# Projection weights in 4096-byte rows through all five ring slots, with the first piece, the forget columns and the own rows handled apart

## The edit

- The weights of keys and values are an input of their own, `w_kv`, with rows of 1024 floats (4096 bytes); before, the eight forget columns stood behind them in rows of 1032 floats. The forget columns of all slices come as one small input `w_f`, and VectorE splits them in three instructions for all `k` together.
- `w_raw` is gone; all five slots are one `ring` of 4096-byte rows. Slices 0 to 7 of the weights take the slots 0, 1, 2, 3, 0, 1, 2, 0, where before they took 0, 1, 2 in turn. Slot 4 holds the first load of tile 1 of x (`xr1`), and the own rows `xo` have a place behind the ring.
- Slice 0 is loaded in two parts, columns 0 to 319 and then, behind the first part of tile 0, the others.
- In the queue the own rows come behind slice 5 (before: behind slice 3), the squares and masks behind the second `load_xt`, and the third `load_xt` stands ahead of block item 2.
- The squares of the own rows are folded by VectorE, behind `w_lower(5)`, not by GpSimd; TensorE sums them behind slice 5 instead of 3. `own_norm` runs in one piece, behind `w_lower(7)`.
- ScalarE's `tok(1)` (squares and root for tile 1) moves from before `square_a(0)` to behind `take_vf(0)`, and `load_xt(2)` still waits for it. VectorE's order follows.

```diff
@@ -75,11 +75,13 @@
 QUAD = 32
 MASKS = P + NS + P
 K_NEW_IN = 6
-RAW = 3
-SLOTS = RAW + 2
-
-
-def build(nc, x_tiles, x_rows, x_own, w_kvf, w_blocks, w_outs, small, squares, masks,
+SLOTS = 5
+FIRST_SLOT = 3
+W_SLOTS = [0, 1, 2, 3, 0, 1, 2, 0]
+W_COLS = KD * P
+
+
+def build(nc, x_tiles, x_rows, x_own, w_kv, w_f, w_blocks, w_outs, small, squares, masks,
           cached_lf, y_t, k_own, v_own, lf_own, k_new, v_new, lf_new, last_u):
     ctx = ExitStack()
     with ctx:
@@ -184,18 +186,18 @@
         kn = put("kn", [P, 2, AD], F32)
         keys_end = spot[0]
 
-        w_raw = put("w_raw", [P, RAW, KVF], F32)
         ring_at = spot[0]
-        ring = put("ring", [P, SLOTS - RAW, KD * P], F32)
+        ring = put("ring", [P, SLOTS, KD * P], F32)
+        side_at = spot[0]
         spot[0] += 2 * KD * P * 4
 
-        early, _ = region(ring_at + KD * P * 4, spot[0])
-        xr1 = early("xr1", [P, KD * P], F32)
+        xr1 = region(ring_at + (SLOTS - 1) * KD * P * 4)[0]("xr1", [P, KD * P], F32)
+        early, _ = region(side_at, spot[0])
         xo = early("xo", [P, KD, OC], F32)
-        sample_p, _ = region(ring_at + 2 * KD * P * 4, spot[0])
+        sample_p, _ = region(side_at, spot[0])
         p_s = sample_p("p_s", [P, PAST], F32)
         pt_s = sample_p("pt_s", [P, PB, P], F32)
-        o_s = region(ring_at + 2 * KD * P * 4)[0]("o_s", [P, P], F32)
+        o_s = region(side_at)[0]("o_s", [P, P], F32)
         first = spot[0]
 
         put, spot = region(first)
...
@@ -424,45 +429,48 @@
                 sp.dma_start(xt[:, :], x_rows[t * P:(t + 1) * P, :]).then_inc(xt_loaded, 16)
 
             def load_w(k):
-                if k >= RAW:
-                    sp.wait_ge(w_low_made, k - RAW + 1)
-                sp.dma_start(w_raw[:, k % RAW, :], w_kvf[:, k, :]).then_inc(raw_loaded[k % RAW], 16)
+                if W_SLOTS[k] in W_SLOTS[0:k]:
+                    sp.wait_ge(w_low_made, max(m for m in range(k) if W_SLOTS[m] == W_SLOTS[k]) + 1)
+                sp.dma_start(ring[:, W_SLOTS[k], :], w_kv[:, k, :]).then_inc(raw_loaded[k], 16)
 
             def load_item(n):
                 i = slot(n)
                 if n >= SLOTS:
                     sp.wait_ge(*item_spent(n - SLOTS))
-                elif i < RAW:
-                    sp.wait_ge(w_low_made, KD)
-                elif i == RAW + 1:
+                elif i == SLOTS - 1:
                     sp.wait_ge(x_low_made, 2)
+                else:
+                    sp.wait_ge(w_low_made, max(k for k in range(KD) if W_SLOTS[k] == i) + 1)
                 sp.dma_start(item(*ITEMS[n]), w_blocks[n]).then_inc(block_loaded[i], 16)
 
             sp.dma_start(small_f[:, :], small).then_inc(small_loaded, 16)
-            load_w(0)
+            sp.dma_start(ring[:, 0, 0:W_FIRST], w_kv[:, 0, 0:W_FIRST]).then_inc(w_part_loaded, 16)
             load_x_part(0, 0, XK, x_first_loaded[0])
+            sp.dma_start(ring[:, 0, W_FIRST:W_COLS], w_kv[:, 0, W_FIRST:W_COLS]).then_inc(raw_loaded[0], 16)
+            sp.dma_start(wf_raw[:, :, :], w_f).then_inc(wf_loaded, 16)
             load_x_part(1, 0, XK, x_first_loaded[1])
             load_w(1)
             load_x_part(0, XK, KD, x_loaded[0])
             load_w(2)
             load_x_part(1, XK, KD, x_loaded[1])
             load_w(3)
+            load_w(4)
+            load_w(5)
             sp.dma_start(xo[:, :, :], x_own).then_inc(xo_loaded, 16)
-            load_w(4)
+            load_w(6)
+            load_w(7)
+            load_xt(0)
+            load_item(0)
+            load_x(2)
+            load_item(1)
+            load_xt(1)
             sp.dma_start(squares_f[:, :], squares).then_inc(consts_loaded, 16)
             sp.dma_start(masks_f[:, :], masks).then_inc(consts_loaded, 16)
-            load_w(5)
-            load_xt(0)
-            load_w(6)
-            load_w(7)
-            load_item(0)
-            load_x(2)
-            load_xt(1)
-            load_item(1)
             load_xt(2)
+            load_item(2)
             sp.dma_start(lf[:, NEW + 1:NB, :], cached_lf).then_inc(cache_lf_loaded, 16)
-            for n in range(2, 5):
-                load_item(n)
+            load_item(3)
+            load_item(4)
             load_x(3)
             load_item(5)
             load_item(6)
@@ -537,10 +545,13 @@
                 act.wait_ge(x_first_loaded[p], 16)
                 act.copy(x_view(p)[:, 0:XK, 0, :], x_raw(p)[:, 0:XK, :]).then_inc(x_first_high, 1)
 
-            def w_high(k, c0=0, c1=KVF):
-                act.wait_ge(raw_loaded[k % RAW], 16 * (k // RAW + 1))
-                act.activation(w_hi[:, k, c0:c1], w_raw[:, k % RAW, c0:c1], ACT.Copy, scale=gx[:, k:k + 1]).then_inc(
-                    w_high_made if c1 == KVF else w_first_high, 1)
+            def w_high(k, c0=0, c1=W_COLS):
+                if c1 == W_COLS:
+                    act.wait_ge(raw_loaded[k], 16)
+                else:
+                    act.wait_ge(w_part_loaded, 16)
+                act.activation(w_hi[:, k, c0:c1], ring[:, W_SLOTS[k], c0:c1], ACT.Copy, scale=gx[:, k:k + 1]).then_inc(
+                    w_high_made if c1 == W_COLS else w_first_high, 1)
 
             def tok(p):
 
@@ -605,28 +616,28 @@
             act.wait_ge(small_loaded, 16)
             w_high(0, 0, W_FIRST)
             x_first(0)
-            w_high(0, W_FIRST, KVF)
+            w_high(0, W_FIRST, W_COLS)
             x_first(1)
             w_high(1)
             x_high(0)
             w_high(2)
             x_high(1)
             w_high(3)
+            w_high(4)
+            w_high(5)
             act.wait_ge(xo_loaded, 16)
             act.activation(own_sq, xo[:, :, :], ACT.Square).then_inc(own_squared, 1)
-            w_high(4)
-            w_high(5)
+            w_high(6)
+            w_high(7)
             act.wait_ge(own_summed, 1)
             act.activation(r_own[:, :], ps[:, 6, 0:OC], ACT.Sqrt, scale=1.0 / DM, bias=eps_c[:, :]).then_inc(own_rooted, 1)
             tok(0)
-            for k in range(6, KD):
-                w_high(k)
-            tok(1)
             square_a(0)
             square_b(0)
+            k_root(0)
             x_high(2)
-            k_root(0)
             take_vf(0)
+            tok(1)
             square_a(1)
             square_b(1)
             k_root(1)
@@ -785,12 +796,6 @@
             pool.memset(neg_ct_s[:, :].bitcast(F32), 0.0).then_inc(sample_c_cleared, 1)
             pool.memset(neg_ct[:, :].bitcast(F32), 0.0).then_inc(c_cleared, 1)
 
-            pool.wait_ge(own_squared, 1)
-            for n, half in enumerate((CJ, 2, 1)):
-                if n:
-                    pool.wait_ge(own_folded, n)
-                pool.tensor_tensor(own_sq[:, 0:half, :], own_sq[:, 0:half, :], own_sq[:, half:2 * half, :], ALU.add).then_inc(own_folded, 1)
-
             def fold(squares, folded, ready):
 
                 for j in range(1, CJ):
@@ -835,10 +840,10 @@
                 v = x_view(p)
                 dve.tensor_tensor(v[:, 0:XK, 1, :], x_raw(p)[:, 0:XK, :], v[:, 0:XK, 0, :].bitcast(F32), ALU.subtract).then_inc(x_first_low, 1)
 
-            def w_lower(k, c0=0, c1=KVF):
-                high, low, n = (w_high_made, w_low_made, k + 1) if c1 == KVF else (w_first_high, w_first_low, 1)
+            def w_lower(k, c0=0, c1=W_COLS):
+                high, low, n = (w_high_made, w_low_made, k + 1) if c1 == W_COLS else (w_first_high, w_first_low, 1)
                 dve.wait_ge(high, n)
-                dve.scalar_tensor_tensor(out=w_lo[:, k, c0:c1], in0=w_raw[:, k % RAW, c0:c1], scalar=gx[:, k:k + 1],
+                dve.scalar_tensor_tensor(out=w_lo[:, k, c0:c1], in0=ring[:, W_SLOTS[k], c0:c1], scalar=gx[:, k:k + 1],
                                          in1=w_hi[:, k, c0:c1].bitcast(F32), op0=ALU.mult, op1=ALU.subtract).then_inc(low, 1)
 
             def tok(p):
@@ -936,34 +941,41 @@
             dve.wait_ge(small_loaded, 16)
             w_lower(0, 0, W_FIRST)
             x_first(0)
-            w_lower(0, W_FIRST, KVF)
+            w_lower(0, W_FIRST, W_COLS)
+            dve.wait_ge(wf_loaded, 16)
+            fs = slice(W_COLS, KVF)
+            link(dve.tensor_tensor(wf_raw[:, :, :], wf_raw[:, :, :], gx[:, :].unsqueeze(2).to_broadcast([P, KD, NH]), ALU.mult))
+            link(dve.tensor_copy(w_hi[:, :, fs], wf_raw[:, :, :]))
+            dve.tensor_tensor(w_lo[:, :, fs], wf_raw[:, :, :], w_hi[:, :, fs].bitcast(F32), ALU.subtract).then_inc(wf_made, 1)
             x_first(1)
             w_lower(1)
             x_low(0)
             w_lower(2)
             x_low(1)
-            w_lower(3)
+            for k in range(3, 6):
+                w_lower(k)
 
             link(dve.tensor_scalar(gq_new[:, :], gq[:, :], HD ** -0.5, None, ALU.mult))
             dve.tensor_tensor(gq_prompt[:, :], gq_new[:, :], gk[:, :], ALU.mult)
-            for k in range(4, 6):
-                w_lower(k)
+            dve.wait_ge(own_squared, 1)
+            for n, half in enumerate((CJ, 2, 1)):
```

(37 more changed lines are left out.)

## The computation

```python
def mixer_layer(x, norm_g, w_in, b_f, q_g, k_g, conv_w, att_g, conv_g, w_out, ...):
    h = rmsnorm(x, norm_g)
    q, k, v, g_a, f_pre, cb, cc, ch, g_c = jnp.split(h @ w_in, SPLIT_POINTS, axis=-1)
    q = rmsnorm(q.reshape(b, n, N_HEADS, HEAD_DIM), q_g)
    k = rmsnorm(k.reshape(b, n, N_HEADS, HEAD_DIM), k_g)
    logf = jax.nn.log_sigmoid((f_pre + b_f).astype(jnp.float32))
    ...
    att = fox_attention(q, k_all, v_all, c[:, p_len:], c, ...)   # c = cumsum(logf), past frames from the cache
    u = cc * ch
    y = sum(conv_w[i] * u_pad[:, i:i + n] for i in range(CONV_W))
    z = cb * y
    mix = jnp.concatenate([rmsnorm(att, att_g) * jax.nn.silu(g_a),
                           rmsnorm(z, conv_g) * jax.nn.silu(g_c)], axis=-1)
    return x + mix @ w_out, k, v, logf, u_pad[:, -(CONV_W - 1):]
```

## Baseline

| | |
|---|---|
| time, median of 3 runs | 218.04 us (217.99 to 218.54) |
| profiled execution, its own time | 219.8 us |
| its span, slowest core (core 7) | 218.0 us |
| spans of cores 0 to 7 | 214.6, 215.5, 217.5, 216.1, 216.7, 217.0, 216.5, 218.0 us |
| busy on core 7 | PE 207.2 us (95%), DVE 115.7, ACT 96.9, POOL 15.0 |
| PE instructions from 20 to 30 us, cores 0 to 7 | 60, 60, 56, 56, 60, 60, 61, 51 |
| granted PE clock from 9.36 to 20 us, cores 0 to 7 | 0.73, 0.77, 0.72, 0.84, 0.73, 0.75, 0.75, 0.82 |
| DMA share and rate on core 7, 0 to 9.36 us | 0.73, 164 GB/s |
| the same, 9.36 to 20 us | 0.99, 300 GB/s |
| the same, 20 to 30 us | 0.89, 267 GB/s |
| PE on core 7 from 60 to 120 us | busy 60.0 us, 447 matmuls, clock 1.00 |

### Its profile

One profiled execution on the slowest core, in us unless ns is written; L12 is line 12 of the kernel. 1 busy time (PEld: TensorE's weight loads), 2 busy tenths in 40 slices (PEclk: granted clock), 3 DMA queues, 4 the chain that ended last, 5 costly groups with the idle time before them and its releaser, 6 DMA issues. The chain is left out here.

```text
span 218.0 us, 3882 instructions; the slowest of 8 cores (214.6 to 218.0 us)
## 1 busy us (share of the span) xinstructions
PE 207.2 (95%) x1553; PEld 196.8 (90%) x1553; DVE 115.7 (53%) x279; ACT 96.9 (44%) x179; POOL 15.0 (7%) x33
## 2 busy tenths in 40 slices
PE   8399899999999999999999999999999699999994
PEld 8299799999999999999979999999989478888994
DVE  0472693706546524695640453313499686667442
ACT  2455637534754543531406354528443643444410
POOL 6001500000000000000010000300000000000223
PEclk9878899889999999999999899999999979999999
DMA  5999893997554553135359923293589910000003
GB/s 94 291 285 309 224 339 97 280 286 301 194 192 144 185 165 135 37 159 192 96 180 271 337 84 98 74 347 159 165 227 293 366 28 0 0 3 0 3 0 107
DMA packets 12674, 36.77 MB, mean 169 GB/s; under 512 B 1776, under 2 KB 3952, under 8 KB 12656
## 3 DMA queue, kind: packets, MB, share of 16 engines
q1 hardware_dynamic: 12656, 36.52, 52.4%
HBM read 35.14 MB, written 1.37 MB: 168 GB/s over the span
## 5 line engine op out<-in xcount | busy, mean ns | idle before, releaser
L1202 PE MATMUL ps<-w_hi,xh 128*128 128x320 f32 (+1 forms) x192 | 64.7, 337 | 3.5 <-DVE xh L836 2.9
L1203 PE MATMUL ps<-w_lo,xh 128*128 128x320 f32 (+1 forms) x192 | 62.5, 326 | 0.0
L1204 PE MATMUL ps<-w_hi,xh 128*128 128x320 f32 (+1 forms) x192 | 62.5, 325 | 0.0
L1202 PEld LDWEIGHTS ps<-w_hi,xh 128*128 128x128 f32 x192 | 37.3, 194 | 4.6 <-DVE w_lo L841 4.4
L1204 PEld LDWEIGHTS ps<-w_hi,xh 128*128 128x128 f32 x192 | 37.3, 194 | 0.0
L1203 PEld LDWEIGHTS ps<-w_lo,xh 128*128 128x128 f32 x192 | 37.3, 194 | 0.0
L1243 PE MATMUL ps<-ho,w_raw 128*128 128x140 f32 (+1 forms) x224 | 29.8, 288 | 0.0
L1243 PEld LDWEIGHTS ps<-ho,w_raw 128*128 128x128 f32 x224 | 29.0, 194 | 0.0
L1243 PE MATMUL ps<-ho,ring 128*128 128x140 f32 (+1 forms) x160 | 20.8, 285 | 0.0
L1243 PEld LDWEIGHTS ps<-ho,ring 128*128 128x128 f32 x160 | 20.3, 191 | 0.0
L841 DVE SCALAR_TENSOR_TENSOR w_lo<-w_raw,small_f,w_hi 128x1032 fp32r<-128x1032 f32 (+2 forms) x9 | 10.6, 1173 | 14.9 <-ACT w_hi L542 14.9
(11 more groups left out here) (208 smaller groups left out, 275.1 us busy)
## 6 DMA issues: line engine op xcount, KB each, us to landing
w_raw<-in_w_blocks SPq DMA_DIRECT2D x18, 512.0 KB, 7.0
ring<-in_w_blocks SPq DMA_DIRECT2D x14, 512.0 KB, 5.9
w_raw<-in_w_kvf SPq DMA_DIRECT2D x8, 516.0 KB, 7.4
xt<-in_x_rows SPq DMA_DIRECT2D x8, 512.0 KB, 6.2
outs<-in_w_outs SPq DMA_DIRECT2D x8, 512.0 KB, 10.6
xr<-in_x_tiles SPq DMA_DIRECT2D x6, 512.0 KB, 6.5
xr<-in_x_tiles SPq DMA_DIRECT2D x2, 384.0 KB, 8.6
xo<-in_x_own SPq DMA_DIRECT2D x1, 568.0 KB, 8.8
```

What stands on the lines that cost most here:

```text
L1202: pe.matmul(out, a_hi, b_hi_, start=first, stop=False)
L1203: pe.matmul(out, a_hi, b_lo_, start=False, stop=False)
L1204: return pe.matmul(out, a_lo, b_hi_, start=False, stop=last)
```

## Expected

The prediction took TensorE to bound the kernel: 0.7 us from the start, 0.4 from slice 3 and 1.0 from the fold, less a few tenths at item 2, gave about -1.6 us, so 216.4 us, range 214.6 to 218.1.

## On the chip

Change in run time: +1.3%.

The changed kernel takes 220.9 us (median of 4 runs, 220.66 to 221.05) against 218.01 us before (217.55 to 218.54). The ratio is 1.0133, with a 95% interval from 1.0115 to 1.0152: slower by 2.9 us, where 216.4 us had been forecast, and outside the range. Its profiled execution took 221.02 us; the spans of cores 0 to 7 were 216.1, 217.3, 214.1, 216.5, 215.0, 218.8, 213.3 and 219.2 us. In some executions, whatever the kernel, some cores are held at a lower clock and the time is longer, and these are left out wherever times are compared.

What follows compares the result with a forecast made beforehand.

Steps and rivals of the forecast that it cites:

- TensorE bounds the kernel: TensorE is busy all the time from 60 to 120 us; a first-stage gain should reach the end almost whole.
- block 2's weights would leave about 3 us behind the end of the stage: Third load of x rows waits for ScalarE work behind the first stage, putting block item 2 about 3 us after its end.
- a few tenths: Possible loss, in us, from block item 2 being issued behind the first stage's end.
- a slack of 8 us: TensorE asks for block item 2 8.0 us after the first stage's end (44.71 less 36.67).
- no lower clock follows the wait: The sum of about -1.6 us had no clock term; TensorE's clock falling in item 2's gap stood only in the adverse case.
- the strongest way to the other side: No gain at the start, item 2 1.5 to 2 us late on every core, clock falling: 219.0 us; slower had chance 0.09.
- the start gains 0.7 us: Slice 0: TensorE starts about 1.5 us earlier, remaining bytes arrive as before; 0.7 us from VectorE having the second part sooner.
- the waits for slice 3 and for GpSimd's fold: First-stage TensorE waits on core 7, 0.4 us ahead of 20.32 and 1.0 us ahead of 24.77, both expected to go.
- worth 1.4 us: Gain on core 7 from losing the slice 3 wait (0.4 us) and the GpSimd fold wait (1.0 us).
- 1.6 us less on core 7: Whole sum: 2.1 us gained on core 7, less a few tenths lost at block item 2, about -1.6 us.
- the 216.3 given for core 5: Core 5, at 217.0 us, gains mostly the start's 0.7 us and would end near 216.3 us.

## Afterwards

### Why the prediction was wrong

The main cause of the slowdown is the place of the tile-1 squares and root on ScalarE, `tok(1)`, together with the order of one DMA queue. The third load of x rows waits until `tok(1)` has read the buffer. The change moved `tok(1)` from before the end of the first stage (the first two tiles, taken slice by slice) to behind it, so the load was issued 2.3 to 2.4 us behind that end on every core (before: from 3.8 us ahead of it to 0.1 us behind it, over two traces), and the weights of own block 2, next in the queue, left just after it and landed too late. Every core idled ahead of that block, for 0.8 to 2.7 us. Moving `tok(1)` alone in the kernel before made the way from the stage's end to block 2 1.65 us longer in the mean of the cores (9.17 against 7.52 us) and took the kernel from 217.73 to 220.85 us, a ratio of 1.0166 (1.0102 to 1.0229); the full change measured 1.0133 (1.0115 to 1.0152) and made the same way 1.6 us longer. The changed kernel with block 2's weights issued ahead of that load, and slice 0 of the weights loaded whole, is at 1.0005 (0.9971 to 1.004).

A smaller cost may stand beside it, the loading of slice 0 in two parts. With block 2 put right, the cores took 214.5 us in the mean with the slice in two parts and 213.7 us with it whole, on one chip; on another 215.8 and 215.6. How much of the 2.9 us is the split's is therefore open, between nothing and about 0.9 us. The rest of the change makes no gain that can be seen in the time.

Point by point:

- **That TensorE bounds the kernel, and that a gain or loss in the first stage reaches the end almost whole**, held. In the means of eight cores, block 2 started 2.2 us later than in the second trace of the kernel before (44.91 against 42.70 us), and the cores ended 2.4 us later (216.3 against 213.9).
- **That block 2's weights would leave about 3 us behind the end of the stage**, held: 2.65 us on the slowest core. **That this costs a few tenths** is the step that failed. The prediction set 3 us against a slack of 8 us and so allowed the load 5 us. From its issue until TensorE could use it the load took 5.6 to 7.5 us over the eight cores, 7.5 on the slowest, with the x rows ahead of it and two more blocks of 512 KB issued within 3 us behind it in flight (that these made it slow was not tried apart). The slack was too large as well: TensorE reached block 2 after 7.5 us and not 8.0, which had been read at a clock of 0.87. So that core idled for 2.65 us. The kernel before had a better price: on its slowest core the three block loads behind these x rows took 8.9 us in the median from issue to landing (7.3 in a second trace), and nobody waited only because they left early, from 3.0 us ahead of the stage's end to 1.0 us behind it over the cores of both traces. The chain behind `tok(1)` was in the prediction; its length was not read from the loads that it holds back.
- **That no lower clock follows the wait** is half right. The clock was put into the strongest way to the other side, but not into the sum. On three of eight cores it fell to its lower level behind the wait and took 1.7 us there, on the slowest core too. But the kernel before loses 1.7 us in the same manner on three of eight cores, behind a wait of 2.0 us near 170 us, and in the trace of the changed kernel only one core fell there. From block 2 to the end the cores took 171.4 us in the mean against 171.2 before, and core 7, the slowest, 172.2 against 172.0. So the lower clock is no net part of the loss in these traces; with `tok(1)` moved alone it may be 0.6 us (171.8).
- **That the start gains 0.7 us because the bytes of slice 0 arrive as before** failed. On the slowest core the first part was there at 4.93 us instead of 7.67, and TensorE began 1.2 us earlier; but the second part was there at 10.23 us, 2.6 us later than the whole slice had been, and the second group of matmuls started 1.5 us later, not 0.7 earlier. In between TensorE stood still for 3.25 us, and the clock was at 0.59 in the mean from 12 to 18 us, against 0.67 and 0.91 in two traces of before. In the means of eight cores the second group came 0.8 us later and the stage ended 0.6 us later than in the second trace of before. With block 2 put right, the stage ended at 35.0 us with the slice in two parts and at 34.7 in one, in the means of six cores; why the whole spans on that chip differ by 0.9 us and not 0.3 is open.
- **That the waits for slice 3 and for GpSimd's fold go**, held: neither is there on any core of the changed kernel. **That this is worth 1.4 us** did not. The two were read from one core of one execution (which took 1.8 us more than the kernel's median), and the row for slice 3 has 0.16 us of idle time, not 0.4. In that same trace five of eight cores have no wait for the fold at all; in a second one it kept three cores waiting, for 1.18, 0.34 and 0.25 us, and the slowest core was the one with 0.25. With the order put right and slice 0 whole, all that these waits gave was a stage that ended 0.3 us earlier in the mean, 34.87 against 35.18 us.
- **That 1.6 us less on core 7 is 1.6 us less of the time** was a gap in the sum. The time is that of the slowest core, and core 2, at 217.5 us, was not followed; with the 0.7 us of the start alone it would have ended at 216.8, behind the 216.3 given for core 5.

The strongest way to the other side that the prediction named (block 2 late on every core, no gain at the start, the clock falling in the gap) is near to what happened, with the clock falling on three cores and block 2 late by 0.8 to 2.7 us; its time was put at 219.0 us and its chance was the smallest of the three, and it measured 220.9. It deserved more, since its main link, from `tok(1)` to block 2, stood in the diff and in the trace of before.

### What to carry to other kernels

Where one queue issues loads in order, a load that waits for compute holds up all behind it: after moving a piece of compute, look for the loads that wait for it, and price the ones behind them by the time from issue to use of that same load in the trace before, with all that is in flight at that point, not by the best landing seen. A wait of TensorE of about 2 us may draw a stretch at the lower clock behind it, on some cores and not on others; whether it adds to the time is seen only against the stretches that the kernel before has already. And a wait read from one core of one execution is a term of the sum only if the other cores, or a second trace, have it too.

### What the runs showed of the hardware

- In the trace of the changed kernel and in that of the kernel before with `tok(1)` moved, idle gaps of TensorE of 1.88, 2.29, 2.51, 2.65 and 3.02 us ahead of block 2 were followed by a stretch at the lower clock (0.50, 1.2 GHz), worth about 1.7 us; gaps of 1.74, 1.90 and 2.31 us on other cores of the same two kernels were not. In two more traces a gap of 4.08 us was followed by one, and gaps of 2.33 and 2.35 us were not (nor was one of 2.75 us on a core that stood at 0.81). One and the same gap of 2.0 us, near 170 us, drew it on three of eight cores of the kernel before and on one of eight of the changed one. So at about 2 us the fall comes on some cores and not on others.
- The first trace of the kernel before has a granted clock of 0.81, between its two levels, on all cores for 8 to 15 us from 19 to 22 us on, and again later on cores 2 to 7; the second trace of the same kernel has no such stretch, and its slowest core took 215.4 us instead of 218.0. In one run two cores stayed at 0.81 from 21 to 180 us and took 234 us. The Trainium skill, TensorE: Matmul & The Clock Gate, Seeing it yourself, tells of a peak-current limiter that takes a whole die to 13/16 of the full clock once three of its cores run dense matmuls, and holds it while the load lasts. The level agrees (0.81); that it lasts as long as the load does not hold here, since eight cores with the same dense work ran without it, and two cores of a die were held at it while their two neighbours were not.
- Loading a 512 KB slice as 160 KB and 352 KB, with a 128 KB load between them, brought the first part 2.7 us earlier and the second 2.6 us later than the whole, on core 7. From 3 to 6 us that core moved 50, 56 and 85 GB/s, in the first trace of the kernel before 111, 173 and 182. This does not hang on the loads alone: with the same loads at the start, core 7 of the changed kernel with block 2 put right moved 170, 218 and 101 GB/s.
